# Projections of a 256-token transformer step on TensorE: matmul pairs of 512 and 256 columns, with the row scales and the squares of the norms moved

## The chip, the cores and the metric

One core of a Trainium2 chip runs the whole program in one launch. The metric is the device time of one execution in microseconds (us). Matrix products run on TensorE (PE), each with a weight load of its own (PEld); ScalarE (ACT), VectorE (DVE) and GpSimd (POOL) do the elementwise work, and SyncE (SP) issues the DMAs of the weights. PE writes only to PSUM, eight banks of 512 f32 columns per partition. The engines run in program order and wait for each other through semaphores.

## The reference, cut to what matters

Two transformer blocks in f32, on 256 tokens of width 1024. The first has a SwiGLU layer, a mixer (an RWKV-7 recurrence with low-rank gates, beside windowed means) and a second SwiGLU layer; the second block has sliding-window and differential attention, cross attention to a memory of 256 rows, and an MLP with squared ReLU. What the change touches is the norm ahead of each projection, and the projection:

```python
y = xf * lax.rsqrt(jnp.mean(xf * xf, axis=-1, keepdims=True) + RMS_EPS)   # rms_norm, then (y * g)
return (jax.nn.silu(x @ w_gate) * (x @ w_up)) @ w_down                    # swiglu, D_FF = 2816
p = h @ w_in[l]
p_rw = p_rw + (token_shift(p_rw) - p_rw) * mu_shift[l]                    # first RWKV_COLS columns
u = rms_norm_2(x, g_mlp[l]) @ w_up[l]
x = x + jnp.square(jax.nn.relu(u)) @ w_down[l]                            # D_FF_2 = 4096
```

The factor of a row (one over the root of the mean square) belongs to a token. The kernel therefore multiplies x by the gain alone ahead of the product, and applies the row's factor to the result.

## The kernel before

**Units.** The weights are cut into 280 units of 128 x 1024 f32 (512 KB). SP loads each into one of three buffers `raw`; ACT rounds it to fp32r (`whi`, L1026), DVE takes the rest (`wlo` = raw - whi, L1392), and both go into a ring of six. Activations are split in the same way into a high and a low half: `XT[:, c, 0:256]` and `XT[:, c, 256:512]`. A product is then hi x hi + hi x lo + lo x hi. ACT and DVE prepare a unit some four units ahead of PE; a unit's place in the ring is free when PE has used the unit six before it (`unit_used`).

**Column units** (`a_unit`, 180 of the 280) hold 128 columns of a weight: eight blocks c of 128 rows, the weight stationary, the activations moving, the result transposed (128 columns on the partitions x 256 tokens). Each block is three matmuls of 256 columns into `bank[:, 0:T]`. **Row units** (`b_unit`, `b_half`, `b_last`, 100 of them) hold 128 rows; the weight moves, in matmuls of 512 columns.

**Stages in order:** FFN1 (44 column units, 22 row units: gate and up of chunk j, then down of chunk j-1), mixer input (18 column units, called WIN here, index i), the recurrence, its output (8 row units), FFN2 as FFN1, keys and values of the memory (CKV, 16 column units), attention input (WIN2, 18), attention, its output (8 row units), cross queries (CQ, 8), cross attention, its output (8 row units), MLP (32 column, 32 row units).

**Norms.** At the start of a stage PE transposes x (`norm_t`), ACT and DVE write the halves (`norm_hi`, `norm_lo`). Then ACT sums the squares (`norm_sums`, L1047), DVE takes the reciprocal and a diagonal matrix (`norm_scale`, L1426), PE multiplies it with ones (`row_scale`), and ACT copies the row factors, now the same on every partition, to SBUF (L1055: `RRB_FFN`, `RRB_MIX`, `RRB_MEM`, `RRB_ATT`). DVE multiplies each result by it as it leaves PSUM. In the MLP the factor is squared and put into the last update of x.

**Order.** Every engine's program is written out by hand; a stage's loop says in each step which splits an engine does, and then its evacuations. Each wait stands at its place in this order, so what comes behind it on the engine waits too.

**The mixer input** is the stage with most dependencies. DVE, for each i below 14: the split of unit i+4, the product with `RRB_MIX` (L1533), the difference to the token before (L1535), the blend (L1537, which counts `w_mix`). At i = 9 follow eight scans and their corrections (L1544 to L1549), at 11 to 14 the rest of the set-up. ACT turns the first two blends into gates (L1134, waits for `w_mix` 2), on which PE's `lora(0)` behind unit 4 waits; at i = 10, when `w_mix` is 10, it does twelve activations (L1153 to L1158). POOL does three products of 128x1024 here. PE leaves the stage when the last of the 18 sums is there (`w_sum` 18).

Of the kernel before, what the change touches and what calls it, by code (L numbers as in the profile page):

```python
# [14 lines left out]
P = 128  # L15
# [105 lines left out]
def build(nc, t, out):  # L121

    ctx = ExitStack()
    with ctx:
# [40 lines left out]
        GS, SG, UL, HS = (ar(2048 + 768 * k, 3, T) for k in range(4))  # L165
        RRB_FFN = ar(5120, T)
# [6 lines left out]
        RFAC = SMALL[:, 380:382]  # L173
        ONES = SMALL[:, 384:512]
# [28 lines left out]
        RRB_MIX = ar(EX + 1312, T)  # L203
# [65 lines left out]
        RRB_MEM, RRB_ATT = ar(23552, T), ar(23808, T)  # L269
        CTM = ar(24064, 2, T)  # L270
        CQ = ar(0, KC, T)
# [4 lines left out]
        def sems(names):  # L276
# [15 lines left out]
        g_sum, silu, h_val, h_hi, h_ready = \  # L292
            sems("g_sum silu h_val h_hi h_ready")

        r_relu, r_hi, r_ready = \
            sems("r_relu r_hi r_ready")

        w_zero, w_sum, w_mix, lora_act, lora_mm, sw_done, sa_done = \
            sems("w_zero w_sum w_mix lora_act lora_mm sw_done sa_done")
# [16 lines left out]
        rope_arg, rope_tab, lam_arg, lam_exp, q_sum, rope_mm, rope_done = \  # L316
            sems("rope_arg rope_tab lam_arg lam_exp q_sum rope_mm rope_done")
# [4 lines left out]
        c_sum, ct_mm, ct_ev = \  # L322
            sems("c_sum ct_mm ct_ev")
# [23 lines left out]
        RRB_N = {"ffn1": 1, "mix": 2, "ffn2": 3, "mem": 4, "mix2": 5, "cross": 6}  # L347
# [108 lines left out]
        def _(pe):  # L456
# [3 lines left out]
            def a_unit(n, dn, bank, after=None):  # L460
# [73 lines left out]
            def ffn(b, f):  # L534
                J = FC * f

                def gate_up(j, n, dn=0, dj=0, after=None):
# [3 lines left out]
                    if after:  # L541
                        row_scale(PS[0], RRB_N[after])
# [6 lines left out]
                gate_up(0, 0, after=("ffn1", "ffn2")[f])  # L549
                gate_up(1, 2)  # L550
# [18 lines left out]
            def mix():  # L569
# [25 lines left out]
                for i in range(N_WIN):  # L595
# [3 lines left out]
                    if i == 0:  # L599
# [184 lines left out]
            def attention():  # L784
# [11 lines left out]
                for i in range(N_CKV):  # L796
# [5 lines left out]
                    if i == 0:  # L802
# [125 lines left out]
            def cross():  # L928
                norm_t("cross")
                for i in range(KC):  # L930
# [3 lines left out]
                    if i == 0:  # L934
                        pe.wait_ge(x_upd, 4 * 5)
                        row_scale(PS[0], RRB_N["cross"])
                pe.wait_ge(rrb_ready, RRB_N["cross"])
# [81 lines left out]
        def _(act):  # L1019
# [16 lines left out]
            def norm_sums(q, src, upd):  # L1036

                if q:
                    act.activation(SMALL[:, 346 + q:347 + q], con("eps"), ACT.Sqrt)  # L1039
                for tt in range(NT):  # L1040
# [26 lines left out]
            def ffn(b, f):  # L1067
                J = FC * f

                def chunk(j, i=None):  # L1070
                    dj, dn = (0, 0) if i is None else (i * 2, i * 6)
                    q = j % 2

# [7 lines left out]
                    next_split(0)  # L1081
                    next_split(1)
                    act.wait_ge(g_sum, J + j + 1 + dj)
# [23 lines left out]

            def deviation(wv):
# [18 lines left out]
            def mix():  # L1127
                row_scale(RRB_MIX, PS[0], RRB_N["mix"])
                for i in range(N_WIN):
                    split_to(B_WIN + i + LEAD + 1)  # L1130
# [78 lines left out]
            def attention():  # L1209
                row_scale(RRB_MEM, PS[6], RRB_N["mem"])  # L1210
                norm_sums(4, X, 3)
                for i in range(N_CKV):
                    split_to(B_CKV + i + LEAD + 1)
# [10 lines left out]
                for i in range(N_WIN2 + 1):  # L1224
                    if i < N_WIN2:
                        split_to(B_WIN2 + i + LEAD + 1)
# [7 lines left out]
                    if k == 5 or k >= 14:  # L1234
                        act.wait_ge(vt_mm, n_vt + 1)
                        act.activation(VT2[:, :, n_vt * P:(n_vt + 1) * P], PS[7 - 4 * (n_vt % 2)][:,
                            0:T].rearrange("p (a b) -> p a b", a=NT), ACT.Copy).then_inc(vt_ev, 1)
# [56 lines left out]
            def value(i):  # L1294
                k = i - KC
                act.wait_ge(ct_mm, k + 1)
                act.activation(CVT[:, :, k * P:(k + 1) * P], PS[6 + i % 2][:, 0:T].rearrange("p (a b) -> p a b",
                    a=NT), ACT.Copy).then_inc(ct_ev, 1)

            def cross():  # L1300
                split_to(B_CQ + LEAD)
                norm_hi("cross", "g_cross_2")
                norm_sums(6, X, 5)
                row_scale(RRB_MEM, PS[0], RRB_N["cross"])
# [779 lines left out]
```

## Time and profile before

| | us |
|---|---|
| median of 3 runs (lowest, highest) | 1076.35 (1074.59, 1076.88) |
| the profiled execution | 1075.12 |
| its span, first to last instruction | 1073.2 |
| TensorE busy in the span | 1012.0 |
| VectorE, ScalarE, GpSimd busy | 663.3, 490.2, 70.5 |

The mean granted TensorE clock of the profiled execution is 0.979 of the full 2.4 GHz; in some stretches it is half of that. Matmuls overlap in the records: the step from the start of one to the start of the next is what one costs, and is shorter than its mean duration.

### The profile page before, as it was taken

To read this page: it belongs to the slowest core of one execution; us is meant where nothing else is said; L and a number is where in the kernel's file an instruction comes from. 1 tells how busy PE (TensorE), PEld (TensorE's weight loads), DVE (VectorE), ACT (ScalarE), POOL (GpSimd) and SP (SyncE) were. 2 spreads that over 40 slices of the span, in tenths; PEclk is the share of its full clock that TensorE was granted. 3 is DMA by queue.
4 is the path that set the end of the run, shared out by engine and by line. 5 is a ranking of instruction groups with operands and counts; after the bars stand their busy time and mean duration, and the time that the engine had idled before them with its cause. 6 is when DMAs were issued, how large, how long until landed. Compare 5 with 4: busy or idle time off the path is not lost.

```text
span 1073.2 us, 18930 instructions
## 1 busy us (share of the span) xinstructions
PE 1012.0 (94%) x7020; PEld 930.7 (87%) x7020; DVE 663.3 (62%) x1005; ACT 490.2 (46%) x806; POOL 70.5 (7%) x79
## 2 busy tenths in 40 slices
PE   7999999899799899999999999999999998999997
PEld 6899999798688886899999988998888887999996
DVE  4665555578894753765555577677646446555554
ACT  5544444566122121644444374533745545445542
POOL 3002000002240320000000000000300000000000
PEclk9999999999899999999999999999799998999999
DMA  6777656453310100576666746454034236565661
GB/s 200 213 238 219 185 178 190 122 158 100 97 41 2 39 2 1 167 209 192 178 191 179 235 118 190 140 169 161 20 98 138 79 99 196 180 191 178 194 190 64
DMA packets 204896, 154.01 MB, mean 144 GB/s; under 512 B 5947, under 2 KB 190624, under 8 KB 204848
## 3 DMA queue, kind: packets, MB, share of 16 engines
q1 hardware_dynamic: 203760, 151.35, 47.5%
q0 software_dynamic: 1088, 2.00, 0.7%
q8 instruction: 32, 0.52, 0.2%
q14 instruction: 16, 0.13, 0.0%
HBM read 152.28 MB, written 1.05 MB: 143 GB/s over the span
## 4 chain that ended last, share of the span: by engine, by line
PE 52%; ACT 3%; DVE 2%; DMA 1%; issue 1%; DVEq 0%; ACTq 0%
PE ps L458 52%; DMA raw<-in_w_ckv 1%; ACT XT L1062 1%; ACT arena L1047 1%; DVE wlo L1392 0%; ACT whi L1026 0%; PE ps L529 0%; ACT L1039 0%; DVE X L1411 0%; PE ps L792 0%; DVE X L1461 0%; DVE arena L1848 0%; DVE arena L1844 0%; ACT SMALL L1049 0%; DVE arena L1786 0%
## 5 line engine op out<-in xcount | busy, mean ns | idle before, releaser
L458 PE MATMUL ps<-XT,whi 128*128 128x256 f32 x2880 | 533.5, 287 | 7.7 <-DVE XT L1437 7.7
L458 PEld LDWEIGHTS ps<-XT,whi 128*128 128x128 f32 x2880 | 458.6, 193 | 17.6 <-issue 6.6
L1392 DVE TENSOR_TENSOR wlo<-raw,whi 128x1024 fp32r<-128x1024 f32 x280 | 343.7, 1231 | 151.5 <-ACT whi L1026 148.9
L458 PE MATMUL ps<-XT,wlo 128*128 128x256 f32 x1440 | 409.2, 284 | 0.0
L1026 ACT ACTIVATE whi<-raw 128x1024 fp32r<-128x1024 f32 x280 | 293.2, 1055 | 215.3 <-PE ps L458 127.7
L458 PEld LDWEIGHTS ps<-XT,wlo 128*128 128x128 f32 x1440 | 277.8, 193 | 0.0
L458 PE MATMUL ps<-whi,H 128*128 128x512 f32 x608 | 179.0, 395 | 5.9 <-DVE H L1952 4.0
L458 PE MATMUL ps<-arena 128*128 128x128 f32 (+7 forms) x1160 | 145.8, 298 | 14.0 <-DVE arena L1661 5.5
L458 PEld LDWEIGHTS ps<-arena 128*128 128x128 f32 (+3 forms) x1160 | 133.4, 192 | 28.1 <-DVE arena L1661 5.8
L458 PEld LDWEIGHTS ps<-whi,H 128*128 128x128 f32 x608 | 110.5, 191 | 25.5 <-DVE H L1952 4.2
L458 PE MATMUL ps<-wlo,H 128*128 128x512 f32 x304 | 96.0, 394 | 0.0
L458 PEld LDWEIGHTS ps<-wlo,H 128*128 128x128 f32 x304 | 57.7, 190 | 12.8
L458 PE MATMUL ps<-whi,XT 128*128 128x512 f32 x192 | 57.3, 404 | 2.0 <-DVE XT L1436 2.0
L1090 ACT ACTIVATE H<-arena 128x256 fp32r<-128x256 f32 x44 | 18.4, 419 | 80.3 <-DVE arena L1488 80.3
L1180 ACT ACTIVATE arena<-ps 128x512 f32<-128x512 f32 x24 | 14.3, 597 | 67.7 <-PE ps L458 67.7
L458 PEld LDWEIGHTS ps<-whi,XT 128*128 128x128 f32 x192 | 35.5, 190 | 11.0 <-DVE XT L1436 2.7
L2047 POOL TENSOR_TENSOR arena<-arena,CON 128x512 f32<-128x512 f32 x24 | 35.6, 1483 | 82.7 <-DVE arena L1657 48.5
L1340 ACT ACTIVATE arena<-ps 128x256 f32<-128x256 f32 x32 | 12.3, 383 | 60.4 <-PE ps L458 60.4
L1949 DVE TENSOR_TENSOR arena<-arena 128x256 f32<-128x256 f32 x32 | 13.6, 424 | 33.4 <-ACT arena L1340 33.4
L1491 DVE TENSOR_TENSOR H<-arena,H 128x256 fp32r<-128x256 f32 x44 | 18.7, 426 | 24.4 <-ACT H L1090 24.4
L1488 DVE TENSOR_TENSOR arena<-ps,arena 128x256 f32<-128x256 f32 x44 | 18.6, 424 | 22.0 <-PE ps L458 21.4
L458 PE MATMUL ps<-wlo,XT 128*128 128x512 f32 x96 | 31.1, 396 | 0.0
(232 smaller groups left out, 641.8 us busy)
## 6 DMA issues: line engine op xcount, KB each, us to landing
raw<-in_ffn_w_gate SPq DMA_DIRECT2D x44, 512.0 KB, 4.1
raw<-in_ffn_w_up SPq DMA_DIRECT2D x44, 512.0 KB, 3.8
raw<-in_ffn_w_down SPq DMA_DIRECT2D x44, 512.0 KB, 4.0
raw<-in_w_in SPq DMA_DIRECT2D x36, 512.0 KB, 3.9
raw<-in_w_up SPq DMA_DIRECT2D x32, 512.0 KB, 4.6
raw<-in_w_down SPq DMA_DIRECT2D x32, 512.0 KB, 3.5
raw<-in_w_out SPq DMA_DIRECT2D x16, 512.0 KB, 3.4
raw<-in_w_ckv SPq DMA_DIRECT2D x16, 512.0 KB, 5.1
```

Source lines behind the costliest of these rows:

```text
L458: return pe.matmul(o, st, mv, start=start, stop=stop, skip_group_check=True)
L1026: act.activation(whi[:, n % RING, :], raw[:, n % RAW, :], ACT.Copy).then_inc(hi_ready, 1)
L1047: act.activation(SQJ, src[:, tt, :], ACT.Square, accum_out=SS[:, tt:tt + 1]).then_inc(ss, 1)
L1062: ins = act.activation(XT[:, c, 0:T], PS[4 + b][:, (c % 2) * T:(c % 2 + 1) * T], ACT.Copy, scale=vec(gain, c))
L1090: act.activation(H[:, q, 0:T], HS[:, q, :], ACT.Copy).then_inc(h_hi, 1)
L1180: act.activation(mats[g]["TS"][:, :, :], PS[3 * g][:, :].rearrange("p (a b) -> p a b", a=4), ACT.Copy).then_inc(t_ev, 1)
L1340: act.activation(UL[:, q, :], PS[4 + q][:, 0:T], ACT.Relu).then_inc(r_relu, 1)
L1392: dve.tensor_tensor(wlo[:, n % RING, :], raw[:, n % RAW, :], whi[:, n % RING, :].bitcast(F32), sub).then_inc(lo_ready, 1)
L1488: dve.tensor_tensor(HS[:, q, :], PS[6 + q][:, 0:T], SG[:, q, :], mul).then_inc(h_val, 1)
L1491: dve.tensor_tensor(H[:, q, T:2 * T], HS[:, q, :], H[:, q, 0:T].bitcast(F32), sub).then_inc(h_ready, 1)
L1949: dve.tensor_tensor(HS[:, q, :], UL[:, q, :], UL[:, q, :], mul).then_inc(h_val, 1)
L2047: pool.tensor_tensor(M["LEV"].rearrange("p (h c) s -> p h c s", h=2), M["LT"][:, :, 0:2, :], mask.broadcast_to([P, 2, 2, P]), ALU.mult).th ...
```

## The change

- **Column units:** of each block, one matmul of 512 columns (`whi` with both halves of XT, into the whole bank) and one of 256 (`wlo` with the high half), where there were three of 256. The bank's right half then holds the hi x lo part. ACT copies it to SBUF (`GL`, `UL`, `WLOW`, `CLOW`; a helper `low` in WIN, CKV, WIN2 and CQ), and DVE adds it to the left half as it leaves PSUM.
- **Row factors** can't be applied in the same instruction as that sum. FFN: a product on DVE for the gate; the up half's factor still lies in the last update. WIN, i below 14: a product on POOL (`scale_rows`), and the difference and blend of unit i move one step later in DVE's order (`shift(i - 1)` behind the sum of i); i from 14 on: a product on DVE. CKV: a product on DVE for the eight keys; the values take it in ACT's copy, now two per unit. WIN2: in the rope tables. CQ: in the exponent's scale; its `row_scale` goes.
- **Later:** `row_scale` stands behind unit 2 of WIN (it was behind 0), behind the up unit in FFN, behind unit 1 in CKV. In WIN and FFN2, `norm_hi` and `norm_lo` stand ahead of the split of the stage's fourth unit. The MLP's `norm_sums(7)` stands between its chunks 1, 2 and 3, its `norm_scale` at the end. Its ReLU goes from ACT to DVE, which also takes the square in that instruction.

```diff
@@ TensorE
-                    mm(bank[:, 0:T], whi[:, s, cs], XT[:, c, 0:T], start=(c == 0), stop=False)
-                    mm(bank[:, 0:T], whi[:, s, cs], XT[:, c, T:2 * T], start=False, stop=False)
+                    mm(bank[:, :], whi[:, s, cs], XT[:, c, :], start=(c == 0), stop=False)
...
-                    if i == 0:
+                    if i == 2:
                         row_scale(PS[0], RRB_N["mix"])
@@ ScalarE
+            def low(i, n, bank, dst, sem_low, sem_sum, base=0):
+                split_to(n + LEAD + 1)
+                act.wait_ge(unit_used, n + 1)
+                if base + i >= 2:
+                    act.wait_ge(sem_sum, base + i - 1)
+                act.activation(dst[:, i % 2, :], bank[:, T:2 * T], ACT.Copy).then_inc(sem_low, 1)
...
-                for j in range(3):
-                    chunk(j)
+                chunk(0)
+                chunk(1)
+                norm_sums(7, X, 6, [0])
+                chunk(2)
+                norm_sums(7, X, 6, [1])
@@ VectorE, FFN
-                    dve.tensor_tensor(GS[:, q, :], PS[4 + q][:, 0:T], RRB_FFN, mul).then_inc(g_sum, 1)
+                    dve.tensor_tensor(GS[:, q, :], PS[4 + q][:, 0:T], GL[:, q, :], add).then_inc(g_raw, 1)
+                    dve.wait_ge(g_raw, J + j + 1 + dj)
+                    dve.tensor_tensor(GS[:, q, :], GS[:, q, :], RRB_FFN, mul).then_inc(g_sum, 1)
@@ VectorE, WIN
+                def shift(k):
...
+                    dve.wait_ge(w_scaled, k + 1)
+                    dve.tensor_tensor(WDF[:, k % 2, :], before, now, sub).then_inc(own_dve, own.next())
+                    dve.wait_ge(own_dve, own.n)
+                    dve.scalar_tensor_tensor(dst, WDF[:, k % 2, :], mu, now, mul, add).then_inc(w_mix, 1)
...
+                        dve.tensor_tensor(WRAW[:, i % 2, 1:T + 1], ps, low, add).then_inc(w_sum, 1)
+                    if 1 <= i <= 14:
+                        shift(i - 1)
@@ VectorE, CKV
+                    if k < 0:
...
+                        dve.tensor_tensor(CK[:, i, :], CK[:, i, :], RRB_MEM, mul).then_inc(own_dve, own.next())
@@ GpSimd
+                pool.tensor_tensor(now, now, RRB_MIX, ALU.mult).then_inc(w_scaled, 1)
+            for k in range(13):
+                scale_rows(k)
```

VectorE at steps 9 and 10 of WIN, before (split, product, difference, blend of one unit each time; the scans of step 9 between the blends of units 9 and 10):

```order
L1533 TENSOR_TENSOR arena<-ps,arena 128x256 [waits unit_used]
L1535 TENSOR_TENSOR arena<-arena 128x256 [waits w_sum]
L1537 SCALAR_TENSOR_TENSOR arena<-arena,VEC 128x256 [waits own_dve]
L1544 SCALAR_TENSOR_TENSOR arena<-arena 128x128 [waits sw_done]
L1544 SCALAR_TENSOR_TENSOR arena<-arena 128x128 x7
L1546 COPY arena<-arena 128x8 [waits own_dve]
L1549 TENSOR_SCALAR arena<-arena 128x128 [waits own_dve]
L1549 TENSOR_SCALAR arena<-arena 128x128 x7
L1392 TENSOR_TENSOR wlo<-raw,whi 128x1024 [waits unit_used,hi_ready]
```

The same place now:

```order
L1574 TENSOR_TENSOR arena<-ps,arena 128x256 [waits w_mix,w_low]
L1554 TENSOR_TENSOR arena<-arena 128x256 [waits w_scaled]
L1556 SCALAR_TENSOR_TENSOR arena<-arena,VEC 128x256 [waits own_dve]
L1583 SCALAR_TENSOR_TENSOR arena<-arena 128x128 [waits sw_done]
L1583 SCALAR_TENSOR_TENSOR arena<-arena 128x128 x7
L1585 COPY arena<-arena 128x8 [waits own_dve]
L1588 TENSOR_SCALAR arena<-arena 128x128 [waits own_dve]
L1588 TENSOR_SCALAR arena<-arena 128x128 x7
L1419 TENSOR_TENSOR wlo<-raw,whi 128x1024 [waits unit_used,hi_ready]
L1574 TENSOR_TENSOR arena<-ps,arena 128x256 [waits w_mix,w_low]
L1554 TENSOR_TENSOR arena<-arena 128x256 [waits w_scaled]
L1556 SCALAR_TENSOR_TENSOR arena<-arena,VEC 128x256 [waits own_dve]
```

The first difference and blend here are those of unit 8; those of unit 9, which make `w_mix` 10, are the last two rows, behind the scans, a split and a sum.

ScalarE at the same place, before (the last row of `lora(3)`'s results, splits, the twelve activations, splits):

```order
L1147 ACTIVATE arena<-ps 128x256 [waits lora_mm]
L1026 ACTIVATE whi<-raw 128x1024 [waits unit_used,raw_full1]
L1026 ACTIVATE whi<-raw 128x1024 [waits unit_used,raw_full2]
L1153 ACTIVATE arena<-arena,VEC 128x256 [waits omk_ready,sa_done,w_mix]
L1153 ACTIVATE arena<-arena,VEC 128x256 x3
L1155 ACTIVATE arena<-arena,SMALL,VEC 128x256 x4
L1158 ACTIVATE arena<-arena,VEC 128x256 x4
L1026 ACTIVATE whi<-raw 128x1024 [waits unit_used,raw_full0]
```

And now, with a copy of the low half (L1124) for each unit:

```order
L1165 ACTIVATE arena<-ps 128x256 [waits lora_mm]
L1027 ACTIVATE whi<-raw 128x1024 [waits unit_used,raw_full1]
L1124 ACTIVATE arena<-ps 128x256 [waits w_sum,unit_used]
L1027 ACTIVATE whi<-raw 128x1024 [waits unit_used,raw_full2]
L1124 ACTIVATE arena<-ps 128x256 [waits w_sum,unit_used]
L1171 ACTIVATE arena<-arena,VEC 128x256 [waits omk_ready,sa_done,w_mix]
L1171 ACTIVATE arena<-arena,VEC 128x256 x3
L1173 ACTIVATE arena<-arena,SMALL,VEC 128x256 x4
L1176 ACTIVATE arena<-arena,VEC 128x256 x4
L1027 ACTIVATE whi<-raw 128x1024 [waits unit_used,raw_full0]
```

The order of the twelve activations and the split behind them is the same; between the splits stand the copies of units 9 and 10.

## Rows read from the trace of the kernel before

**Rows 1.** The page: an engine's busy time, share, instructions.
```profile
PE   1012.0 (94%) x7020; PEld 930.7 (87%) x7020; DVE 663.3 (62%) x1005; ACT 490.2 (46%) x806; POOL 70.5 (7%) x79
```
**Rows 2.** Waits of PE: total us, times, longest.
```profile
PE ps L458 <- DVE arena L1426: 6.6, 4, 2.6
...
PE ps L619 <- DVE arena L1525: 4.2, 1, 4.2
PE ps L458 <- DVE H L1952: 4.0, 1, 4.0
PE ps L792 <- DVE arena L1786: 2.9, 2, 2.6
```
**Rows 3.** Timeline of PE, MLP: a column unit's first matmul, the next unit's first.
```profile
900.01 0.40 PE L458 MATMUL ps<-XT,whi 128*128 128x256 f32 x2
...
902.88 0.63 PE L458 MATMUL ps<-whi,H 128*128 128x512 f32 x2
```
**Rows 4.** Timeline of PE, row unit behind attention.
```profile
791.20 1.07 PE L458 MATMUL ps<-whi,XT 128*128 128x512 f32 x4
792.11 0.61 PE L458 MATMUL ps<-wlo,XT 128*128 128x512 f32 x2
792.56 1.07 PE L458 MATMUL ps<-whi,XT 128*128 128x512 f32 x4
```
**Rows 5.** Windows: stretch, its us; PE, PEld, DVE, ACT, POOL busy; clock.
```profile
283.00:288.00 5.00, 4.96 (x35) 4.63 (x37) 1.44 (x3) 2.28 (x4) 0.00 (x0) 0.66 0.64 197
...
888.70:895.00 6.30, 6.29 (x18) 5.13 (x19) 4.25 (x5) 3.36 (x6) 0.00 (x0) 0.51 0.76 216
```
**Rows 6.** Timeline of PE in WIN: the row scale, the first gates.
```profile
213.14 0.70 PE L458 MATMUL ps<-arena,SMALL 128*128 128x256 f32 x2 [2.65 <-DVE arena L1426]
...
225.27 1.13 PE L458 MATMUL ps<-arena,LWA 64*128 64x256 f32 x4
```
**Rows 7.** Timeline of ACT in WIN.
```profile
213.88 0.38 ACT L1055 ACTIVATE arena<-ps 128x256 f32<-128x256 f32 x1 [1.51 <-PE ps L458]
...
220.26 0.42 ACT L1134 ACTIVATE arena<-arena 32x256 f32<-32x256 f32 x1 [1.86 <-DVE arena L1537]
...
223.20 3.00 ACT L1026 ACTIVATE whi<-raw 128x1024 fp32r<-128x1024 f32 x3
...
247.95 1.71 ACT L1153 ACTIVATE arena<-arena,VEC 128x256 f32<-128x256 f32 x4 [3.20 <-DVE arena L1537]
...
253.13 1.99 ACT L1026 ACTIVATE whi<-raw 128x1024 fp32r<-128x1024 f32 x2
```
**Rows 8.** Timeline of DVE in WIN.
```profile
215.24 1.23 DVE L1392 TENSOR_TENSOR wlo<-raw,whi 128x1024 fp32r<-128x1024 f32 x1 [2.08 <-ACT whi L1026]
216.38 0.42 DVE L1533 TENSOR_TENSOR arena<-ps,arena 128x256 f32<-128x256 f32 x1
216.83 0.42 DVE L1535 TENSOR_TENSOR arena<-arena 128x256 f32<-128x256 f32 x1
...
247.83 2.62 DVE L1544 TENSOR_TENSOR_SCAN arena<-arena 128x128 f32<-128x128 f32 x8
...
254.72 1.22 DVE L1392 TENSOR_TENSOR wlo<-raw,whi 128x1024 fp32r<-128x1024 f32 x1
...
259.89 2.17 DVE L1535 TENSOR_TENSOR arena<-arena 128x256 f32<-128x256 f32 x1
```
**Rows 9.** Timeline of POOL in WIN.
```profile
258.54 3.24 POOL L2025 TENSOR_TENSOR arena<-arena 128x1024 f32<-128x1024 f32 x1 [161.40 <-DVE arena L1554]
```
**Rows 10.** Timeline of DVE in CKV: the rope arguments, the split behind.
```profile
652.28 0.28 DVE L1740 CAST arena<-arena 128x256 f32<-128x256 int32 x1
...
658.67 1.21 DVE L1392 TENSOR_TENSOR wlo<-raw,whi 128x1024 fp32r<-128x1024 f32 x1
```
**Rows 11.** Timeline of ACT at the MLP's start.
```profile
879.77 1.28 ACT L1039 ACT_TABLE_LOAD   x1
...
883.91 1.99 ACT L1026 ACTIVATE whi<-raw 128x1024 fp32r<-128x1024 f32 x2
```

More of the change, by code:

```diff
@@ L164, in build @@
         DIAG = ar(0, NT, P)
-        GS, SG, UL, HS = (ar(2048 + 768 * k, 3, T) for k in range(4))
-        RRB_FFN = ar(5120, T)
+        GL, GS, SG, UL, US, HS = (ar(2048 + 768 * k, 3, T) for k in range(6))
+        RRB_FFN = ar(7680, T)
         SQJ = ar(6656, D)
@@ L1034, in split_to, with norm_sums @@
                     splits.next()
-            def norm_sums(q, src, upd):
-                if q:
+            def norm_sums(q, src, upd, tiles=range(NT)):
+                if q and 0 in tiles:
                     act.activation(SMALL[:, 346 + q:347 + q], con("eps"), ACT.Sqrt)
-                for tt in range(NT):
+                for tt in tiles:
                     if upd:
@@ L1072, in chunk @@
                     q = j % 2
+                    n_gate, n_up = (0, 1) if j == 0 else (3 * j - 1, 3 * j)
                     def next_split(k):
@@ L1129, in mix @@
                 for i in range(N_WIN):
-                    split_to(B_WIN + i + LEAD + 1)
+                    low(i, B_WIN + i, PS[W_BANKS[i % 4]], WLOW, w_low, w_sum)
                     if i == 2:
@@ L1212, in attention @@
                 for i in range(N_CKV):
-                    split_to(B_CKV + i + LEAD + 1)
+                    low(i, B_CKV + i, PS[Q_BANKS[i % 4]], CLOW, c_low, c_sum)
                     if i == 2:
@@ L1225, in attention @@
                     if i < N_WIN2:
-                        split_to(B_WIN2 + i + LEAD + 1)
+                        low(i, B_WIN2 + i, PS[Q_BANKS[i % 4]], CLOW, q_low, q_sum)
                     if i == 1:
@@ L1235, in attention @@
                         act.wait_ge(vt_mm, n_vt + 1)
-                        act.activation(VT2[:, :, n_vt * P:(n_vt + 1) * P], PS[7 - 4 * (n_vt % 2)][:,
-                            0:T].rearrange("p (a b) -> p a b", a=NT), ACT.Copy).then_inc(vt_ev, 1)
+                        for tt in range(NT):
+                            ins = act.activation(VT2[:, tt, n_vt * P:(n_vt + 1) * P],
+                                                 PS[7 - 4 * (n_vt % 2)][:, tt * P:(tt + 1) * P], ACT.Copy,
+                                                 scale=RR[:, tt:tt + 1])
+                        ins.then_inc(vt_ev, 1)
                         n_vt += 1
@@ L1296, in value @@
                 act.wait_ge(ct_mm, k + 1)
-                act.activation(CVT[:, :, k * P:(k + 1) * P], PS[6 + i % 2][:, 0:T].rearrange("p (a b) -> p a b",
-                    a=NT), ACT.Copy).then_inc(ct_ev, 1)
+                for tt in range(NT):
+                    ins = act.activation(CVT[:, tt, k * P:(k + 1) * P], PS[6 + i % 2][:, tt * P:(tt + 1) * P], ACT.Copy,
+                                         scale=RMEM[:, tt:tt + 1])
+                ins.then_inc(ct_ev, 1)
             def cross():
+                norm_hi("cross", "g_cross_2")
                 split_to(B_CQ + LEAD)
-                norm_hi("cross", "g_cross_2")
-                norm_sums(6, X, 5)
-                row_scale(RRB_MEM, PS[0], RRB_N["cross"])
+                for i in range(KC):
+                    low(i, B_CQ + i, PS[C_BANKS[i % 4]], CLOW, c_low, c_sum, N_CKV)
+                    if i == 0:
+                        norm_sums(6, X, 5)
                 split_to(B_CO + RING)
@@ L1309, in cross @@
                         e, q = CSC[:, j, m * T:(m + 1) * T], 2 * j + m
-                        ins = act.activation(e, PS[j][:, m * T:(m + 1) * T], ACT.Exp, scale=1.0 / 16,
+                        ins = act.activation(e, PS[j][:, m * T:(m + 1) * T], ACT.Exp, scale=RQ16[:, j // 2:j // 2 + 1],
                                              bias=CNM[:, q:q + 1], accum_out=CSUM[:, q:q + 1])
@@ L1417, in norm_scale @@
                     dve.wait_ge(rrb_mm, nth - 1)
-                dve.reciprocal(RR, MS).then_inc(own_dve, own.next())
+                dve.reciprocal(rr, MS).then_inc(own_dve, own.next())
                 dve.wait_ge(own_dve, own.n)
@@ L1805, in attention @@
                             dve.wait_ge(rope_tab, 2)
+                            dve.tensor_tensor(RC, RC, RRB_ATT, mul).then_inc(own_dve, own.next())
+                            dve.tensor_tensor(RSN, RSN, RRB_ATT, mul).then_inc(own_dve, own.next())
                             dve.wait_ge(lam_exp, 1)
```

147 lines of the change are left out of this document (82 added, 65 removed).

## The prediction

> **What bounds the kernel now.** I read the page first: TensorE is busy 94% of the span, VectorE 62%, ScalarE 46% [rows 1]. So the question for each stage is which few things TensorE waits for; the list of its waits answers that, and the entries that this change can touch are small: 6.6 us for the row scales' diagonals (L1426), 4.2 for the last sum of WIN, 4.0 at the MLP's start, 2.9 at the keys of the memory [rows 2]. The reader is to see that nearly everything else is matmuls back to back, where only the number and price of the matmuls count, and that those four places are where another engine's order sets the end. Then I read the timelines of those places, and the windows for the clock. The sum is made against the profiled execution's own 1075.12 us (span 1073.2 and 1.9 around it), 1.2 below the median; 1.2 is added at the end.
>
> **Pairs of matmuls.** A column unit of the MLP starts at 900.01 and the next unit at 902.88: 2.87 us for 24 matmuls of 256 columns, 120 ns each [rows 3]. Six matmuls of 512 columns start between 791.20 and 792.56, 1.36 us, 226.7 ns each [rows 4]. A block goes from 3 x 120 = 360 to 226.7 + 120 = 346.7 ns. That is 13.3 ns a block, 0.107 us a unit, 19.2 us over 180 units. It counts only where TensorE sets the pace. I leave out 14 units of WIN, the first 10 of CKV, where VectorE sets it, and the first four units of the two FFNs and the MLP, which lie in the terms for their starts: 144 units, **-15.4**.
>
> The Trainium skill speaks against this term: by "TensorE: Matmul & The Clock Gate", section "Back-to-back issue gap", an isolated matmul of N columns takes N/2.4 + 2.5 ns. By it the pair would save one 2.5 ns a block, 2.9 us over these units and not 15.4. The rows show 13.3 ns above 256/2.4 and above 512/2.4 alike, so the measurement decides.
>
> **Row scales.** Waits for L1426 come to 6.6 us in four places [rows 2]; 2.65 of it is WIN's [rows 6] and belongs to that stage below. Behind a unit more work the diagonal is there in time. Of the other 3.95 I count 2.9 as gained and leave 1.05 to CKV, where TensorE would only wait later: **-2.9** (bounds -3.95 and 0).
>
> **MLP.** ScalarE's squares lie between 879.77 and 883.91, ahead of the splits [rows 11]. Taken away from there, the hidden activations come up to 4.1 us earlier and the wait of 4.0 in L1952 [rows 2] nearly goes: 3.6. Behind that wait the granted clock was 0.51 for 6.3 us (1.2 GHz of 2.4) [rows 5], which costs 6.3 x 0.49 = 3.1. The squares return between chunks, where a table load of 1.28 [rows 11] and a part of the squares fall on ScalarE ahead of the next chunk's splits; I give back 1.9 (bounds 0 and 4.1). -3.6 - 3.1 + 1.9 = **-4.8**.
>
> **The FFNs.** In the loops the copy on ScalarE (0.38, as L1055 [rows 7]) and the extra product on VectorE (0.42, as L1533 [rows 8]) stand beside splits. Per step of three units VectorE has 3 splits of 1.23 and five short operations of 0.42 there, 5.8 us, and TensorE needs 2 x 2.77 + 2.72 = 8.3: covered, at nothing. Uncovered they are once at the ends of each FFN, where the chain is 0.38 + 0.42 longer: 2 x 0.8 = **+1.6** (bounds 0 and 3.2).
>
> **CKV.** VectorE works on rope arguments from 652.28 and reaches the next split at 658.67 [rows 10]; TensorE waits for the sums there (L1786, longest 2.6 [rows 2]). Eight more products ahead of that sum take 8 x 0.42 to 0.45 = 3.4 to 3.6, of which I count all; 0.65 is for the clock and the longer end here, and 0.65 for the end of WIN2, whose last sum also waits for a copy: **+4.8** (bounds +1.3 and 6; nothing here can gain).
>
> **WIN, the start.** TensorE's row scale ran at 213.14 after 2.65 of waiting [rows 6], so unit 0 had ended at 210.49. Behind unit 2 it comes at 210.49 + 2 x 2.77 = 216.0, and the copied factors are there at 216.6, where they were there at 213.88 + 0.38 = 214.26 [rows 7]: 2.3 later. The second blend released the gates at 220.26 [rows 7]. Now a split (1.2) and a sum (0.42) stand ahead of that blend on VectorE, and each blend waits for POOL's product first; three hand-overs are 1.5 by my estimate. 220.2 + 2.3 + 1.2 + 0.45 + 1.5 = 225.7. The gates took ScalarE from 220.26 to 223.20 [rows 7], so `lora(0)` can start at 225.7 + 3.1 = 228.9 against 225.27 [rows 6]: +3.6. TensorE has come there earlier by the 2.65 that it no longer waits and the pairs' 0.5, so it idles 3.6 + 2.65 + 0.5, about 6.8 us. The clock was low behind the MLP's idle time, 3.1 us lost; in another stretch, in the recurrence, it was 0.66 over 5 us, 1.7 lost [rows 5]. I take 2.0, nearer to the second. Start: +5.6 (bounds +1 and +6.7).
>
> **WIN, from the scans on.** `w_mix` 10 releases twelve activations on ScalarE, which ran from 247.95, and the split behind them began at 253.13 [rows 7]. The difference and blend that make it now stand behind the scans and their corrections (from 247.83, 4.4 us together; the scans alone 2.62 [rows 8]), a split of 1.2, a sum of 0.42, and POOL's product: about 9 us later in VectorE's queue. What is queued behind the waiting activation on ScalarE: the split of unit 14 of the stage and the copy of unit 11's low half. VectorE waits for both, and TensorE for VectorE. Some 2.5 of the 9 VectorE covers with work that is in its hands; by about 6 to 6.5 it runs dry, and with what follows the split of 254.72 [rows 8] comes 8.4 later.
>
> Two smaller costs lie behind that. While POOL's product of 258.54 to 261.78 [rows 9] ran, a difference with two SBUF operands took 2.17 where it takes 0.42, though the sum from PSUM does not [rows 8]. A short POOL product is at most a quarter of 3.24, 0.81; three that meet such an operation, 0.6 each, are 1.8. The four units from 14 on get a product on VectorE each, 4 x 0.45 = 1.8. POOL's three long products move onto a fuller VectorE: 2.0, an estimate near one more of the 1.75 just seen. 8.4 + 1.8 + 1.8 + 2.0 = +14.0. The lower bound, with no blocking at all and ScalarE's pause covered further, is 8.4 + 1.8 - 1.2 = 9; the upper is 17, with every short product blocking. TensorE's wait for the last sum of WIN, 4.2 before [rows 2], is where it shows. WIN in all **+19.6** (bounds +10 and +23.7).
>
> On the blocking the Trainium skill has a rule: "SBUF — State Buffer", section "Who interferes with whom": a VectorE instruction with two SBUF inputs and a GpSimd instruction that reads SBUF lock each other out for a whole instruction. The trace agrees (2.17 against 0.42). By the rule the thirteen short products could each hold up a difference or a blend, about 13 x 0.6 = 7.8 rather than the 1.8 taken.
>
> **Sum.** -15.4 - 2.9 - 4.8 + 1.6 + 4.8 + 19.6 = +2.9: 1078.0 for the profiled execution, 1079.2 against the median.
>
> **The rivals.** *Faster (F).* WIN's pause doesn't reach TensorE in full: ScalarE's lead of four units (4 x 2.77 = 11 us) covers most of the 9 us, and the short POOL products block nothing. WIN then costs +11, the sum is -5.7, the time 1070.6. For it: the list of waits has nothing on splits in this stage. Against it: the ring holds no unit that VectorE has not yet split, and VectorE itself waits for the activations' successor. It decides as soon as WIN costs less than 14.5.
> *Between (E).* WIN costs 14.5 to 18.9; losses and gains cancel, 1074.2 to 1078.5, about 1076.
> *No saving per block (G).* The 512-column matmul with `whi` held and XT moving costs as much as the two that it replaces, 240 ns. The term -15.4 goes, and the time is 1079.2 + 15.4 = 1094.6. Against it: the 226.7 ns were measured in the same type and width [rows 4].
> *Loops fall behind (L).* Copies and products push the splits in the loops past TensorE's pace, and the pairs' gain in FFN and MLP (about 100 units, 10.7 us) is waited away: 1089.9. Against it: 5.8 of 8.3 us above; ScalarE has less to do still [rows 1].
>
> **How the numbers follow.** A measurement of this kernel tells about 0.2% from no change, 2.2 us, so "same" is 1074.2 to 1078.5. My forecast (S, WIN 19 to 24, the others near their values): 0.37, 1078.5 to 1087. F: 0.33, 1066 to 1074. E: 0.20. G: 0.04, L: 0.06. The time of the likeliest is 1079. Faster 0.33; same 0.20 and a little from S and F's edges, 0.22; slower 0.45. The range for 8 in 10 goes from 1066 (F with CKV near its lower bound, 3.5 less, too) to 1088, and leaves out G, L and the far ends of F and S.
>
> **What the profile after would show.** Blocks of column units at 347 ns in FFN and MLP: a unit in 2.77 us. No wait for L1426's diagonal above 0.5 us. No idle time of 4 us with a half clock behind it at the MLP's start. In CKV a longer wait in front of unit 8. In WIN the wait for the first gates 4 to 7 us with a low clock after; ScalarE's twelve activations starting some 9 us later than the scans' end allows, and TensorE's wait for the last sum near 10 us. I am wrong if that last wait stays under 5 us, if the blocks stay at 360 ns, or if TensorE waits for `wlo` in the FFN loops.

## The result, and the profile after

| | before | after |
|---|---|---|
| median of 4 runs, us (lowest, highest) | 1075.56 (1074.59, 1076.88) | 1087.29 (1083.81, 1088.16) |
| profiled execution, us | 1075.12 | 1083.81 |
| mean granted clock in it | 0.979 | 0.973 |

The ratio is 1.0102, interval 1.0076 to 1.0128: slower by 1%. 1079 was forecast, range 1066 to 1088. The profiled execution is the shortest of the four; the other three ran at a mean clock of 0.964 to 0.970, and no profile of them was taken.

The starts of the same units in both traces give the change by stage (us, after minus before): FFN1 -2.8, WIN and the recurrence +18.1, its output +0.9, FFN2 -1.3, CKV +3.2, WIN2 and attention -1.8, cross -1.5, the MLP up to its second row unit -6.7, the rest of the MLP +0.6. They add up to +8.7, the difference of the two profiled executions. Part of the -1.8 is the clock: its mean in WIN2 and attention was 0.96 there, 0.93 before.

First the page's busy times, as in [rows 1]. VectorE and ScalarE took on some 50 us each, and TensorE lost only 7.4:

```profile
PE   1004.6 (93%) x5578; PEld 851.1 (79%) x5578; DVE 716.7 (66%) x1138; ACT 536.7 (50%) x966; POOL 81.3 (8%) x93
```

TensorE's waits, as in [rows 2] (total, times, longest). The diagonals' and the MLP's 4.0 are gone. In WIN there is a new one of 5.9, for the gates; the wait behind unit 14 of the stage (L1598, before L1559) is 7.4 where it was 1.8, and that for the last sum 5.0 where it was 4.2. The keys' wait is 6.3 where it was 2.6. The first row is of before:

```profile
PE ps L458 <- DVE arena L1559: 1.8, 1, 1.8
```
```profile
PE ps L463 <- DVE arena L1598: 7.4, 1, 7.4
PE ps L795 <- DVE arena L1823: 6.3, 1, 6.3
PE ps L463 <- ACT arena L1155: 5.9, 1, 5.9
...
PE ps L622 <- DVE arena L1568: 5.0, 1, 5.0
```

A column unit of the MLP and the row unit behind it, as in [rows 3]. The column unit takes 962.61 - 959.80 = 2.81 us, where 2.77 was forecast, and the row unit 965.40 - 962.61 = 2.79. Before, such a row unit took 905.63 - 902.88 = 2.75. The first row is of before, where the next column unit starts:

```profile
905.63 0.40 PE L458 MATMUL ps<-XT,whi 128*128 128x256 f32 x2
```

```profile
959.80 0.39 PE L463 MATMUL ps<-XT,whi 128*128 128x512 f32 x1
960.03 0.28 PE L463 MATMUL ps<-XT,wlo 128*128 128x256 f32 x1
...
962.61 0.64 PE L463 MATMUL ps<-whi,H 128*128 128x512 f32 x2
...
965.40 0.39 PE L463 MATMUL ps<-XT,whi 128*128 128x512 f32 x1
```

Over 25 steps of the MLP's loop a row and a column unit take 5.593 us together, 5.620 before; the 0.063 won by the column unit is 0.027 for the two.

TensorE at the first gates, as in [rows 6], and the clock in the stretch that follows, as in [rows 5]. After 5.9 us of waiting it runs at half speed: 6.66 us of its work there cost 3.3 more than at full clock, by the clock of 0.51.

```profile
225.74 2.04 PE L463 MATMUL ps<-arena,LWA 64*128 64x256 f32 x4 [5.88 <-ACT arena L1155]
```

The window (us; busy of PE, PEld, DVE, ACT, POOL; clock; DMA), and a second one in the stage's second half, where the clock was low too and 7.58 us of work cost some 3.8 more, reckoned in the same way:

```profile
222.00:232.40 10.40, 6.66 (x18) 5.09 (x19) 6.30 (x10) 6.31 (x10) 1.86 (x3) 0.51 0.43 116
273.30:283.60 10.30, 7.58 (x13) 4.33 (x14) 10.20 (x12) 5.21 (x7) 5.46 (x5) 0.50 0.18 51
```

ScalarE in WIN, as in [rows 7]. The row factors' copy (L1056) waits 3.1 us, and three splits stand behind it; the gates wait for `w_mix` 2; the twelve activations wait 6.1 us for `w_mix` 10, and the split behind them starts at 264.22:

```profile
213.83 0.39 ACT L1056 ACTIVATE arena<-ps 128x256 f32<-128x256 f32 x1 [3.10 <-PE ps L463]
214.11 1.05 ACT L1027 ACTIVATE whi<-raw 128x1024 fp32r<-128x1024 f32 x1
...
222.58 0.41 ACT L1152 ACTIVATE arena<-arena 32x256 f32<-32x256 f32 x1 [3.39 <-DVE arena L1556]
...
259.05 1.70 ACT L1171 ACTIVATE arena<-arena,VEC 128x256 f32<-128x256 f32 x4 [6.13 <-DVE arena L1556]
...
264.22 1.04 ACT L1027 ACTIVATE whi<-raw 128x1024 fp32r<-128x1024 f32 x1
```

VectorE there, as in [rows 8]: scans at 251.83, their corrections, a split, a sum, then difference and blend of unit 9 (L1556, which makes `w_mix` 10), and 6.3 us with nothing to do until ScalarE's split comes:

```profile
251.83 2.62 DVE L1583 TENSOR_TENSOR_SCAN arena<-arena 128x128 f32<-128x128 f32 x8
...
256.27 1.22 DVE L1419 TENSOR_TENSOR wlo<-raw,whi 128x1024 fp32r<-128x1024 f32 x1
257.40 0.42 DVE L1574 TENSOR_TENSOR arena<-ps,arena 128x256 f32<-128x256 f32 x1
257.74 0.41 DVE L1554 TENSOR_TENSOR arena<-arena 128x256 f32<-128x256 f32 x1
258.19 0.82 DVE L1556 SCALAR_TENSOR_TENSOR arena<-arena,VEC 128x256 f32<-128x256 f32 x1
265.29 1.23 DVE L1419 TENSOR_TENSOR wlo<-raw,whi 128x1024 fp32r<-128x1024 f32 x1 [6.28 <-ACT whi L1027]
...
279.88 3.36 DVE L1419 TENSOR_TENSOR wlo<-raw,whi 128x1024 fp32r<-128x1024 f32 x1
```

And GpSimd, as in [rows 9]. Its short product at 257.90 and VectorE's blend at 258.19 run beside each other, and the blend takes 0.82 instead of 0.48; beside its long one of 279.63 a split takes 3.36 instead of 1.22:

```profile
257.90 0.83 POOL L2077 TENSOR_TENSOR arena<-arena 128x256 f32<-128x256 f32 x1 [6.27 <-DVE arena L1574]
...
279.63 2.52 POOL L2090 TENSOR_TENSOR arena<-arena 128x1024 f32<-128x1024 f32 x1
```

### The profile page after: what moved, and what is told of

It reads as the page before. It is cut to its first block, busy times and chain, and to the rows that moved or that the text cites. A ratio compares the mean times of both kernels' runs of the same rounds, so it can differ in the third digit from the quotient of the medians.

```text
span 1081.8 us, 16537 instructions
## 1 busy us (share of the span) xinstructions
PE 1004.6 (93%) x5578; PEld 851.1 (79%) x5578; DVE 716.7 (66%) x1138; ACT 536.7 (50%) x966; POOL 81.3 (8%) x93
## 4 chain that ended last, share of the span: by engine, by line
PE 77%; DVE 11%; ACT 5%; issue 3%; DMA 2%; SPq 0%; POOL 0%; DVEq 0%; ACTq 0%; POOLq 0%
PE ps L463 76%; DVE wlo L1419 3%; DMA raw<-in_w_ckv 1%; ACT whi L1027 1%; DVE XT L1464 1%; ACT XT L1063 1%; ACT arena L1048 1%; DMA raw<-in_ffn_w_gate 1%; PE ps L533 1%; DVE arena L1696 0%; DVE arena L1704 0%; DVE X L1438 0%; DVE arena L1556 0%; DMA raw<-in_w_down 0%; DVE arena L1554 0%
## 5 line engine op out<-in xcount | busy, mean ns | idle before, releaser
L463 PE MATMUL ps<-XT,whi 128*128 128x512 f32 x1440 | 524.5, 406 | 8.0 <-DVE XT L1464 6.6
L463 PEld LDWEIGHTS ps<-XT,whi 128*128 128x128 f32 x1440 | 273.4, 190 | 77.8 <-issue 6.3
L463 PEld LDWEIGHTS ps<-XT,wlo 128*128 128x128 f32 x1440 | 274.6, 191 | 3.9 <-issue 0.5
L1124 ACT ACTIVATE arena<-ps 128x256 f32<-128x256 f32 x60 | 22.7, 379 | 70.0 <-PE ps L463 64.2
L1087 ACT ACTIVATE arena<-ps 128x256 f32<-128x256 f32 x44 | 16.7, 380 | 56.1 <-PE ps L463 56.1
L1092 ACT ACTIVATE arena<-ps 128x256 f32<-128x256 f32 x44 | 16.8, 382 | 45.7 <-PE ps L463 45.7
L1365 ACT ACTIVATE arena<-ps 128x256 f32<-128x256 f32 x32 | 12.2, 381 | 48.5 <-PE ps L463 48.5
```

Of the source, the lines that this page charges most:

```text
L463: return pe.matmul(o, st, mv, start=start, stop=stop, skip_group_check=True)
L1087: act.activation(GL[:, q, :], PS[4 + q][:, T:2 * T], ACT.Copy).then_inc(g_low, 1)
L1092: act.activation(UL[:, q, :], PS[6 + q][:, T:2 * T], ACT.Copy).then_inc(u_low, 1)
L1124: act.activation(dst[:, i % 2, :], bank[:, T:2 * T], ACT.Copy).then_inc(sem_low, 1)
L1365: act.activation(UL[:, q, :], PS[4 + q][:, T:2 * T], ACT.Copy).then_inc(r_low, 1)
```

## The experiments

Ratios are to the kernel before, run on the same chip beside them; the changed kernel's is 1.0102.

**The pair undone.**

```diff
-                    mm(bank[:, :], whi[:, s, cs], XT[:, c, :], start=(c == 0), stop=False)
+                    mm(bank[:, 0:T], whi[:, s, cs], XT[:, c, 0:T], start=(c == 0), stop=False)
+                    mm(bank[:, T:2 * T], whi[:, s, cs], XT[:, c, T:2 * T], start=(c == 0), stop=False)
```

> The changed kernel, but the wide matmul of each block cut into two of 256 columns (whi x high half into the bank's left half, whi x low half into its right half). Same results, same copies and sums; only the pairing is undone. Theory A (the pair of 512 and 256 columns really costs 352 ns in place, 2.82 us a column unit, so it saves half of the 0.107 us forecast): the unit goes back to 2.87 to 2.88 us in the FFN and MLP loops, and the kernel becomes 6 to 9 us longer than the changed one (about 130 units that TensorE paces x 0.055). Rival B (the pair saves the 0.107 us forecast, but something else that came with it, such as the right half of the bank or the copies out of it, costs TensorE 0.05 us a unit): the unit becomes 2.93 us, and the kernel 13 to 16 us longer.

1.0161 (1.0131 to 1.0191). Unlike what the expectation says, the results are not the same: with two accumulations begun in one bank this kernel's sums differ from those of the changed kernel, and only its time is read. The step from matmul to matmul is 120 ns again, the FFN1 stage 194.95 us against 192.49 in the changed kernel and 195.32 before: 56 ns a unit over 44 units. Theory A. In the loops the units take what they took before (2.87 and 2.88 us, the row unit 2.75, in the MLP too), so copies and sums cost TensorE nothing there.

**The order inside a unit, by twos and by fours.**

```diff
-                for c in range(KC):
...
+                for c in range(0, KC, 2):
+                    for k in (c, c + 1):
+                        mm(bank[:, :], whi[:, s, k * P:(k + 1) * P], XT[:, k, :], start=(k == 0), stop=False)
+                    for k in (c, c + 1):
+                        last = mm(bank[:, 0:T], wlo[:, s, k * P:(k + 1) * P], XT[:, k, 0:T], start=False, ...
```

> The changed kernel, with the matmuls of a column unit in another order: two wide ones (blocks c and c + 1), then two narrow ones. Same products, same widths. The step from a wide matmul to the next was 235 ns in a pair and 227 in a row unit, that from a narrow to the next 117. Theory A (the wide matmul pays 8 ns more because a narrow one stands ahead of it, which leaves less time for loading its weights): half of the wide ones now stand behind a wide one, the block costs 347 to 350 ns, the unit 2.78 to 2.80 us, the kernel 2 to 6 us shorter. Rival B (the price belongs to the wide matmul with XT moving, wherever it stands): unit 2.82 us as in the changed kernel, no difference in time beyond 2 us.

1.0034 (1.0020 to 1.0049), about 7 us shorter than the changed kernel, 4.6 in the traces. In the FFN1 loop of the changed kernel a wide matmul takes 235.8 ns to the next start, a narrow one 117.0: 352.8 a block. By twos the means are 232.4 and 115.5: 347.9, nearly the forecast 346.7. Theory A in size; but a wide one takes 232.8 behind a wide one and 233.0 behind a narrow one, so its reason doesn't hold. The MLP rows (columns as above): a column unit is 932.20 - 929.43 = 2.77 us, the row unit behind it 934.93 - 932.20 = 2.73.

```profile
929.43 0.61 PE L463 MATMUL ps<-XT,whi 128*128 128x512 f32 x2
929.88 0.40 PE L463 MATMUL ps<-XT,wlo 128*128 128x256 f32 x2
...
932.20 0.63 PE L463 MATMUL ps<-whi,H 128*128 128x512 f32 x2
...
934.93 0.62 PE L463 MATMUL ps<-XT,whi 128*128 128x512 f32 x2
```

> The changed kernel with the column unit's matmuls grouped by fours (four wide, four narrow). By twos the block cost 347.9 ns against 352.8 in alternation. Theory A (the price is paid at each change between wide and narrow): a quarter of the changes is left, the block costs 345 to 346.5 ns, the unit 2.76 to 2.77 us. Rival B (the price is paid by a wide matmul in some other way, for example by its own loads, and twos have already taken what there is): 347.5 to 348.5 ns, unit 2.78 us.

1.0096 (1.0075 to 1.0116). 230.9 and 118.0: 348.9 ns. Nearer to Rival B: fours are no better than twos, so the price isn't paid per change of width. The row units in between belong to the price: in the FFN loop they take 2.767 us by fours, 2.730 by twos, 2.747 in alternation and before. A step of two column units and one row unit then takes 8.353 us by fours, 8.293 by twos, 8.387 in alternation, 8.500 before. Why alternation costs more than twos stays open. In the total, fours are not told apart from the changed kernel; the trace is 1.6 us longer, with a mean clock of 0.96 in the cross queries and cross attention where the changed kernel's had 1.00.

**The blend of unit 9 ahead of the scans.**

```diff
-                    if 1 <= i <= 14:
+                    if 1 <= i <= 14 and i != 10:
                         shift(i - 1)
                     if i == 9:
+                        shift(9)
```

> The changed kernel, with the difference and blend of WIN's unit 9 (which make w_mix 10) moved ahead of VectorE's eight scans instead of behind the scans, a split and a sum. Nothing else. Theory A (my account of WIN's second half: ScalarE's twelve activations wait for w_mix 10, and the split behind them holds up VectorE and then TensorE): ScalarE's wait of 6.1 us ahead of the activations falls below 3 us, VectorE's idle 6.3 us ahead of the split behind them falls below 2 us, TensorE's 7.4 us wait in front of unit 81 (sum of the reciprocal, L1598) falls by 4 to 7 us; the kernel 4 to 8 us shorter than the changed one. Rival B (the scans and VectorE's own amount of work set the end of WIN): the waits move, and the time stays within 2 us.

1.0038 (1.0014 to 1.0063), some 7 us shorter. ScalarE runs the activations at 251.91 without waiting, VectorE's idle time of 6.3 us is 0.39, and the output stage starts at 343.10 instead of 350.16. TensorE's 7.4 is 4.5, a fall of 2.9 where 4 to 7 was expected. Theory A, with that miss: the order accounts for 6.8 us of WIN and the recurrence, which still take 11.3 more than before. ScalarE's rows:

```profile
251.91 1.71 ACT L1171 ACTIVATE arena<-arena,VEC 128x256 f32<-128x256 f32 x4
...
257.10 1.04 ACT L1027 ACTIVATE whi<-raw 128x1024 fp32r<-128x1024 f32 x1
```

**WIN's row factors on VectorE.**

```diff
-                        dve.tensor_tensor(WRAW[:, i % 2, 1:T + 1], ps, low, add).then_inc(w_sum, 1)
+                        dve.tensor_tensor(now, ps, low, add).then_inc(w_sum, 1)
+                        dve.wait_ge(w_sum, i + 1)
+                        dve.tensor_tensor(now, now, RRB_MIX, mul).then_inc(w_scaled, 1)
+                        shift(i)
...
-                    if 1 <= i <= 14:
-                        shift(i - 1)
...
-            for k in range(13):
-                scale_rows(k)
```

> The changed kernel, but in WIN the row factors are applied by VectorE (one more product of 0.42 us for each of 14 units) and not by GpSimd; difference and blend stand in the same step as the sum again. row_scale stays behind unit 2. Theory A (the deferral and the hand-overs to GpSimd are what costs in WIN, not VectorE's amount of work): w_mix 2 comes 1 to 3 us earlier, w_mix 10 stands ahead of the scans again, WIN as a whole is 6 to 11 us shorter than in the changed kernel although VectorE does 6 us more work. Rival B (VectorE's amount of work sets the pace in WIN): 14 x 0.42 = 6 us more on VectorE, WIN is no shorter, the time within 2 us or longer.

1.0015 (0.9997 to 1.0033), 9 us shorter than the changed kernel, with 6 us more work on VectorE. The gates start at 220.79 instead of 222.58, TensorE's wait for them is 4.4. Theory A: in the traces WIN and the recurrence take 8.4 us less. They still take 9.7 more than before, so about half of WIN's loss has other causes.

**row_scale one unit earlier in WIN** (`if i == 1:` for `if i == 2:`).

> The changed kernel, with WIN's row_scale behind unit 1 instead of unit 2. In the changed kernel ScalarE's copy of the row factors stands ahead of three splits and waited 3.1 us for TensorE; the diagonal was ready at 211.4, row_scale ran at 213.2. Theory A (the place of row_scale sets the start of WIN, by ScalarE standing still): the copy and the three splits come 1.5 to 2.5 us earlier, TensorE's wait for the first gates (5.9) falls to about 4, the kernel is 1.5 to 2.5 us shorter. Rival B (GpSimd's products and the deferred blends alone set the first gates): the wait stays at 5.5 to 6, the time within 1 us.

1.0102 (1.0066 to 1.0137). The place does what A says: the copy at 212.27 instead of 213.83, the wait 3.6, the output stage 2.1 us earlier. The total doesn't move: in its profile the last but one row unit of FFN2 took 9.6 us to the next one, where the changed kernel's took 6.2, and FFN2 gave back the 2.1 and 2.2 more. So Theory A's 1.5 to 2.5 us show in the stage and not in the time.

**The MLP's squares ahead of the stage again** (`norm_sums(7, X, 6)` in front of `mlp()`).

> The changed kernel, with the MLP's sums of squares (and the scale made of them) ahead of the stage again, as before the change. Theory A (their move is a gain of its own, forecast at 4.8 us; the traces show 6.7 up to the third row unit and some 2 given back behind it): the wait of some 4 us in front of the MLP's first row unit is back, with a half clock behind it, and the kernel is 4 to 6 us longer than the changed one. Rival B (what the move wins at the start is given back between the chunks in full, in slower splits): the time is within 2 us of the changed kernel.

1.0169 (1.0133 to 1.0205), 7.2 us longer than the changed kernel by the ratios, more than the 4 to 6 expected; in the traces 5.8 from the MLP's first matmul to its second row unit, of which 1.4 come back up to the end, so 4.4 in the stage. The wait of 4.6 us for L1998 is back, with a clock of 0.76 over 910 to 917. Theory A.

**WIN as before, pairs by twos elsewhere, row_scale behind unit 1; then CKV as before too.**

```diff
+                        if three:
+                            mm(bank[:, 0:T], st, XT[:, k, 0:T], start=(k == 0), stop=False)
+                            mm(bank[:, 0:T], st, XT[:, k, T:2 * T], start=False, stop=False)
...
-                        dve.tensor_tensor(WRAW[:, i % 2, 1:T + 1], ps, low, add).then_inc(w_sum, 1)
+                        dve.tensor_tensor(WRAW[:, i % 2, 1:T + 1], ps, RRB_MIX, mul).then_inc(w_sum, 1)
+                        shift(i)
...
-                        CLOW[:, i % 2, :], add).then_inc(c_sum, 1)
+                        RRB_MEM, mul).then_inc(c_sum, 1)
```

> The changed kernel with WIN as it was before the change (three narrow matmuls a block into one half, the row factor in VectorE's one product, difference and blend in the same step, nothing on GpSimd), row_scale behind unit 1, and the column units of all other stages grouped by twos (two wide, two narrow). Theory A (all of the loss is WIN's): with WIN's 18 us gone and the pairs grouped, the kernel is 12 to 17 us shorter than before the change, 1060 to 1064 us. Rival B (WIN's loss would show up elsewhere, since the recurrence behind it or the clock gives part of it back): less than 8 us shorter than before the change.

1063.86 us, 0.9864 (0.9831 to 0.9896). Theory A: WIN and the recurrence take 127.3 us, 127.6 before, 145.7 in the changed kernel.

> As the kernel with WIN restored, and CKV restored as well (three narrow matmuls, the factor in VectorE's one product, one copy of a value unit), its row_scale behind unit 1. Theory A (CKV is a second, smaller loss, 3 to 5 us, because VectorE's extra products stand ahead of a sum that TensorE already waits for): 2 to 4 us shorter than the kernel with only WIN restored, and TensorE's wait in CKV back from 6.3 us to under 4. Rival B (VectorE's rope arguments set the wait, the products only fill time in which it would wait): within 1 us of it.

1062.19 us, 0.9845 (0.9821 to 0.9870): not told apart from the kernel with only WIN restored. From CKV's first matmul to its unit 10 it takes 37.2 us, 37.6 with CKV as changed, 34.2 before; TensorE's longest wait there is 5.9. The extra products aren't what CKV lost.

**The end of FFN2**: its last chunk ahead of the splits of `w_ckv`, in the changed kernel and in the last one.

```diff
-                    next_split(0)
+                    ends = f == 1 and j == FC - 1
+                    if not ends:
+                        next_split(0)
...
-                    split_to(B_CKV + LEAD)
+                    split_to(B_CKV + 2)
                     norm_hi("mem", "g_mem_2")
+                    split_to(B_CKV + LEAD)
```

> The changed kernel, with only the end of FFN2 in another order: on ScalarE and VectorE the last chunk's copies, sums and products stand ahead of the splits of the first w_ckv units, whose weights are loaded behind 1.6 MB of other data and came at different times; the transposed memory's halves are written after two of those splits. Theory A (the runs of the changed kernel differ, and several others lost 2 to 5 us here, because the copies of the last chunk's low halves stand behind a split that waits for that load): the step of the last but one row unit of FFN2, 6.2 to 10.1 us in seven profiles of kernels with the old order, falls below 5.5; TensorE's wait for L1521 there goes below 1 us; the kernel is 2 to 5 us shorter than the changed one, about 1083, and its runs lie closer together. Rival B (the transposes of the memory wait for the load of the memory itself or for the chunk's own chain): the step stays above 6 us, the time within 1.5 us.

1.0095 (1.0075 to 1.0115), runs from 1084.5 to 1089.5. The step of the last but one row unit is 4.42 us where it was 6.18, and the wait for L1521 (1.6) is gone, but CKV's unit 10 starts at 679.50, 679.72 in the changed kernel: TensorE waits in CKV instead. Rival B in the time, and the runs lie no closer: what scatters them isn't only this.

> WIN and CKV as before the change, pairs grouped by twos in the other stages, and the end of FFN2 as in the run beside it. Theory A: the loss at the end of FFN2 (TensorE's wait of 4.0 us there) goes as well, 2 to 4 us shorter than the kernel without that edit (1062.2): 1058 to 1061 us, 1.5 to 1.9% shorter than before the change. Rival B: that time is given back in CKV, whose VectorE then has the splits ahead of it; within 1 us of 1062.

1058.83 us, 0.9830 (0.9807 to 0.9853): where A put it, though its interval overlaps that of the kernel without this edit.

> As the last kernel (WIN and CKV as before, pairs by twos, FFN2's end reordered), and CKV's row_scale behind unit 0 again instead of unit 1: one line. In the kernel with CKV restored the stretch from CKV's first matmul to that of its unit 10 stayed at 37.2 us, 37.1 in the changed kernel and 34.2 before, so the products that the change added there are not its cause. Theory A (ScalarE's copy of the row factors waits for row_scale, 3.5 us instead of 1.5, and the squares of X, the next splits and VectorE's update of X stand behind it): with row_scale behind unit 0 that copy comes about 2 us earlier, the stretch is 1.5 to 3 us shorter than in the last kernel, and the kernel is 1 to 3 us shorter, 1056 to 1058 us. Rival B (the stretch is set by the loads of w_ckv, which land late in every one of these kernels): the stretch and the time stay within 0.7 us.

1057.37 us, 0.9812 (0.9789 to 0.9834), not told apart from the last. The stretch is 39.8 us, 38.0 in the last kernel: TensorE now waits 4.0 us for the diagonal behind unit 0, and 2.9 for the keys where the last kernel waited 5.3. Neither theory holds. In all these traces unit 10 starts 9.7 to 10.4 us after VectorE begins the rope arguments, which themselves begin 24.5 us into CKV before the change, 26.8 in the changed kernel and 30.1 here. What delays them, and so what costs CKV its 3 us, isn't settled.

## Why the prediction came out as it did

The direction and the stage were right: slower, with WIN as the loss. The time lies inside the range, 0.7 us below its end. The size was not right: +2.9 was forecast, and it is +8.7 between the profiled executions, +11.7 between the medians. There was luck in it: WIN's 18.1 us lie in the band of rival E (14.5 to 18.9, about no change), and the kernel came out slower because the pairs saved half of what was forecast. The block at 352.8 ns lies midway between the forecast and rival G's 360. Rival L did not occur: the FFN loops keep their pace. The steps:

- **Pairs, -15.4: the step that failed in size.** 226.7 + 120 ns was taken from matmuls among their own kind, and the 226.7 from six of them; in the FFN loop the row units' matmuls average 228.9, before and after. In alternation the pair costs 352.8, so a unit saves 0.056 us, and 0.027 in the MLP, where the row unit behind it takes longer. 116 and 28 units save 7.3. The forecast of 347 holds only by twos.
- **WIN, +19.6.** 18.1 measured, 18.3 without the four units of it that the pairs' term counts. Start: `lora(0)` runs 21.3 us behind the stage's first matmul, 18.0 before: +3.3, forecast +3.6. (Its 225.74 can't be set against the forecast 228.9, because FFN1 ended 2.8 earlier.) TensorE idled 5.9 (6.8 forecast) and the clock took 3.3 (2.0): +6.6 where +5.6 was forecast. Second half: 18.3 - 6.6 = 11.7, forecast 14.0. The activations wait 6.1 us and VectorE runs dry for 6.3, as forecast (6 to 6.5); putting that one blend ahead of the scans took 7 us away (8.4 forecast). The last sum's wait was put near 10; it is 5.0, and 7.4 stand behind unit 14 of the stage: 12.4 together, 6.0 before, the same delay at the consumer that comes first. The second low clock, some 3.8 us, had no term; before, 1.7 us were lost there (a clock of 0.60 over 266.0 to 270.3).
- **Blocking.** 1.8 for three short products was too low. Beside GpSimd's product twelve blends take 0.74 to 0.84 instead of 0.48 and one difference 0.85 instead of 0.42: 4 us of VectorE's time. How much of it TensorE waited for was not measured. The Trainium skill's rule ("SBUF — State Buffer", section "Who interferes with whom") puts this pair of instructions down as excluding each other, and the trace agrees, also in the split of 3.36 us. The 2.0 for the three long products was too high: beside them VectorE lost 6.0 us now, and 5.5 before.
- **MLP, -4.8.** -6.7 at the start; +0.6 in the rest, where the pairs save 0.8, so 1.4 came back, 1.2 of it at the units beside which ScalarE's squares now stand: -5.3. The kernel with the squares ahead of the stage gave 1.4 too.
- **Row scales, -2.9.** CQ's went (-1.5 in cross, 0.4 of it the pairs'); FFN2's start won 0.6, 0.2 of it the pairs': -1.5. In WIN and CKV a later row_scale also made ScalarE's copy wait, with squares or splits behind it, which the prediction counted in WIN alone.
- **FFNs, +1.6.** +1.5 at FFN2's end, because ScalarE's copy of the last chunk's low half stands behind splits that wait for the first `w_ckv` loads:

```profile
630.37 1.06 ACT L1027 ACTIVATE whi<-raw 128x1024 fp32r<-128x1024 f32 x1 [3.21 <-DMA raw<-in_w_ckv]
631.99 1.06 ACT L1027 ACTIVATE whi<-raw 128x1024 fp32r<-128x1024 f32 x1 [0.56 <-DMA raw<-in_w_ckv]
632.95 0.37 ACT L1087 ACTIVATE arena<-ps 128x256 f32<-128x256 f32 x1
```

  With that copy ahead of them the step fell from 6.18 to 4.42 us. In other profiles with the old order it was 0.2 to 4.2 us more.
- **CKV, +4.8.** +3.2 measured, but for a reason that fell: without the products the stretch is no shorter.

With these values the terms give -7.3 - 1.5 - 5.3 + 1.5 + 3.2 + 18.3 = +8.9, and +8.7 was measured between the profiled executions. That they close so well is partly chance: no term holds the +0.9 of WIN's output or the clock in WIN2 and attention. The medians are 3 us further apart. What such a difference can be made of shows in the kernel with FFN2's end reordered, whose code from WIN2 on is the changed kernel's: its trace took 98.7 us against 96.8 in WIN2 and attention and 44.3 against 42.8 in the cross queries and cross attention, at a mean clock of 0.95 against 0.96 and 0.96 against 1.00.

## What to carry to other kernels

Price a mix of instructions by its own steps: matmuls of two widths cost more in alternation than each among its kind, and grouping by twos won back 0.039 of the missing 0.051 us a unit. Look at the units behind them, too, which can get slower. When work is put off by one step in an in-order queue, look up what stands between the old and the new place (here eight scans) and who waits for it on another engine; order alone accounts for 7 us of WIN's 18, and the place of row_scale for 2; WIN restored takes all of it away, but the rest was not taken apart. The parts of a change can be kept one by one: pairs by twos and the MLP's squares, with WIN and CKV as before and FFN2's end in its new order, are 1.9% shorter than before.

## What the runs showed of the hardware that was not expected

A 512-column matmul in alternation with a 256-column one costs 235.8 + 117.0 ns, by twos 232.4 + 115.5, by fours 230.9 + 118.0; among its own kind it cost 226.7 behind attention and 228.9 in the FFN loop's row units. The row unit behind such a column unit changes as well: 2.78 us in the MLP's loop, 2.75 before and with the pair undone, 2.73 by twos. In the stretch of half clock from 227.7 to 232 a block takes 0.64 us, which is 768 columns at 1.2 GHz with nothing on top.
